# A hybrid encoder block on eight cores: the recurrence's gate products from split halves, query latents and left branch between the first gates, first inputs in more pieces

## The chip, the cores and the metric

The kernel runs on all 8 cores of one Trainium2 chip, as one program with different data. The cores don't talk to each other: each computes 64 of the 512 tokens' output and, for that, its own copy of whatever needs all 512 tokens. The metric is the device time of the slowest core in microseconds (us). TensorE is written PE here, VectorE DVE, ScalarE ACT, GpSimd POOL, SyncE SP. SP issues every load.

## The reference

One encoder block on x (512 tokens by 1024 features, float32): two token mixers in parallel, merged by gates, then a feed-forward network. Cut to what the change touches, `rglru_bidir` and what surrounds it:

```python
h = rmsnorm(x, norm1_g);  proj = h @ w_in
# proj holds q_a (256), kv_a (128), k_rope (32), lru_x (512), lru_y (512), 2 x 1024 gate logits
xc = sum(xp[:, j:j + s, :] * conv_w[j] for j in range(4)) + conv_b        # of lru_x
xb = xc.reshape(b, s, 4, 128)
r = sigmoid(einsum('bsnc,rncd->rbsnd', xb, w_r) + b_r)                     # r: 2 directions
i = sigmoid(einsum('bsnc,rncd->rbsnd', xb, w_i) + b_i)
a = exp(-8 * r * softplus(-lam));  u = i * xc * sqrt(1 - a * a)
rec = scan_forward(a[0], u[0]) + scan_backward(a[1], u[1])
rec = (gelu(lru_y) * rec) @ w_o_lru
attn = mla_mixer(q_a, kv_a, k_rope, ...) @ w_o_attn
x = x + (sigmoid(g1) * attn + sigmoid(g2) * rec) @ w_out
x = x + (silu(h2 @ w_gate) * (h2 @ w_up)) @ w_down;  out = rmsnorm(x, final_g)     # h2 = rmsnorm(x)
```

## The kernel before

Every engine has its own program, written out by hand; semaphores alone order them (`wait_ge`, `then_inc`). The order of the work on an engine is the order of the code in its block.

PE runs these stages. **Input product** (`lru_in_by`): lru_x for all 512 tokens, kept with features on partitions. The operands are split: `x_hl` holds x as a high and a low half in the reduced float32 type (`F32R`), `w_hi` and `w_lo` the weights; the product is high*high, high*low and low*high. ACT makes the high halves by a copy, DVE the low ones by a subtraction. The eight 128-feature blocks of x lie in four weight units of two blocks each (`lx[0]` to `lx[3]`, names `LX`). In between come the sums of squares (L1054) and, two steps later, the broadcast of the norm (L1061), which needs `diag` from DVE. **Latents** (`latents`, L1087): keys, values and rope of all tokens, from the unsplit `x_all`. **First gate products** (`lru_gates(0)` to `lru_gates(3)`, L1077): one pair is a direction and one of four 128-feature blocks; each pair has two products of 128 by 128 weights `gw` with 128 by 512 of `xc`, in plain float32. **Own rows** (`rows_by`, L1101): query latents QA, left branch LY, later the gate logits GA and GR, of the core's 64 tokens. Then transposes, the query, gate pairs 4 to 7 with GA between them, attention, the merge and the feed-forward network.

Between the input product and the first gate products, DVE writes the normed lru_x into `xs` (`scaled`, L800), POOL fills the few columns that reach over a block of 64 tokens (`halo`, L475 to L481), ACT does the convolution's first tap (`tap`, L577), and DVE the other three (`conv`, L809); the result is `xc`. After the products, ACT does two tanh and an exp and a tanh for each pair (`gates`, L593 and L597). Then come the roots, and DVE the recurrences. ACT then has a row of work without which PE can't go on: `qaT`, `y_tm`, the roots, `latT`, the query, pair 4, `q_bd`.

Loads are of 1 MB, in the order of `LOADS`, into 21 slots (`RING`); a slot's next load waits until PE has used the one before (`native_used`). Eight slots (`LATE`) lie where the split input stood.

## Time and profile before

| | |
|---|---|
| time, median of 3 runs | 204.73 us (204.42 to 205.71) |
| time of the profiled execution | 204.46 us |
| its span, slowest core (first to last instruction) | 202.7 us |
| spans of the 8 cores | 201.0 to 202.7 us |
| PE, DVE, ACT, POOL busy | 95%, 38%, 38%, 13% of the span |
| mean granted clock of PE | 0.87 |

The profile is of one execution. The span ends with the last instruction of the slowest core; 1.8 us of the execution's time lie outside of it. Times in the text are microseconds from the span's start.

### The profile page before, as it was taken

The page shows a single profiled execution, that of the slowest core. Times are in us where ns is not written, and L with a number is a line of the kernel's source. Part 1 is how long each engine was busy: PE and PEld are TensorE (multiplying, and loading weights), DVE is VectorE, ACT ScalarE, POOL GpSimd, SP SyncE. Part 2 cuts the span into 40 slices and gives each one's busy share as a digit, 9 for nine tenths or more (in the row PEclk, how much of TensorE's full clock was granted, in tenths as well). Part 3 has the DMA queues.
Part 4 walks back from the last instruction along what each step waited for, and adds up shares of the span by engine and source line. Part 5 has one row for each costly group of instructions (what it writes and reads, how often), then busy time and mean ns, then how long its engine had stood idle before and what let it go on. Part 6 is the DMA issues. An engine that isn't in the chain of part 4 may idle for free.

```text
span 202.7 us, 2417 instructions; the slowest of 8 cores (201.0 to 202.7 us)
## 1 busy us (share of the span) xinstructions
PE 192.4 (95%) x930; PEld 100.8 (50%) x930; DVE 77.7 (38%) x154; ACT 78.0 (38%) x135; POOL 27.1 (13%) x64
## 2 busy tenths in 40 slices
PE   8859999999999999999999998999999999999991
PEld 8648788995475343232953432333233334774320
DVE  0556757796121999349994202000101000001102
ACT  3448971337985997597521011030101000120001
POOL 6022001374501223001120000000000000000000
PEclk9998889988888988888899899898898888888899
DMA  4899999999999999999999999999999999999301
GB/s 98 260 357 321 337 335 348 325 346 331 343 335 359 322 346 349 322 341 346 320 330 352 333 348 319 338 348 342 338 344 333 349 341 310 354 349 258 125 0 52
DMA packets 9664, 62.34 MB, mean 308 GB/s; under 512 B 1202, under 2 KB 1330, under 8 KB 2612
## 3 DMA queue, kind: packets, MB, share of 16 engines
q1 hardware_dynamic: 9652, 62.19, 91.4%
q8 instruction: 7, 0.11, 0.2%
q14 instruction: 5, 0.04, 0.1%
HBM read 61.92 MB, written 0.26 MB: 307 GB/s over the span
## 4 chain that ended last, share of the span: by engine, by line
PE 77%; DMA 7%; ACT 6%; DVE 5%; SPq 2%; issue 1%; POOL 0%; DVEq 0%; ACTq 0%
PE ps L1246 22%; PE ps L1101 15%; PE ps L1267 11%; DMA raw<-in_wts 7%; PE ps L1077 6%; PE ps L1011 6%; PE ps L1087 5%; PE ps L1198 2%; PE ps L1188 2%; PE ps L1217 1%; PE ps L1186 1%; PE ps L1113 1%; DVE w_lo L724 1%; ACT lru L603 1%; SPq L414 1%
## 5 line engine op out<-in xcount | busy, mean ns | idle before, releaser
L1246 PE MATMUL ps<-late,mix 128*64 128x512 f32 (+2 forms) x144 | 23.1, 478 | 0.2 <-DVE mix L955 0.2
L1011 PE MATMUL ps<-x_hl,w_hi 128*128 128x512 f32 x64 | 20.4, 417 | 0.9 <-ACT w_hi L553 0.9
L1077 PE MATMUL ps<-xc,gw 128*128 128x512 f32 x32 | 17.6, 694 | 0.0
L1246 PEld LDWEIGHTS ps<-late,mix 128*64 128x64 f32 x144 | 10.5, 153 | 11.5 <-issue 9.8
L1011 PE MATMUL ps<-x_hl,w_lo 128*128 128x512 f32 x32 | 12.8, 431 | 2.4 <-DVE w_lo L724 2.4
L1011 PEld LDWEIGHTS ps<-x_hl,w_hi 128*128 128x128 f32 x64 | 13.2, 207 | 3.6 <-issue 1.0
L707 ACT ACTIVATE s_buf<-ps,st 128x512 f32<-128x512 f32 (+1 forms) x3 | 2.0, 652 | 29.8 <-PE ps L1246 29.8
L1101 PE MATMUL ps<-late,xg 128*64 128x512 f32 x48 | 12.7, 672 | 0.0
L597 ACT ACTIVATE lru<-lru,dec 128x512 f32<-128x512 f32 x16 | 12.2, 817 | 0.0
L593 ACT ACTIVATE lru<-ps,hb 128x512 f32<-128x512 f32 x16 | 10.4, 691 | 2.7 <-PE ps L1077 2.7
L1101 PE MATMUL ps<-raw,xg 128*64 128x128 f32 (+2 forms) x80 | 11.0, 435 | 0.0
L1077 PEld LDWEIGHTS ps<-xc,gw 128*128 128x128 f32 x32 | 6.6, 218 | 7.9 <-issue 7.9
L489 POOL TENSOR_TENSOR lru<-lru,cst 128x8 f32<-128x8 f32 x8 | 5.7, 716 | 33.4 <-DVE lru L839 33.4
L449 POOL TENSOR_TENSOR st<-st,nhalf 128x4 f32<-128x4 f32 (+1 forms) x4 | 3.2, 798 | 51.5 <-DVE st L959 25.4
L1087 PE MATMUL ps<-raw,lru 128*128 128x160 f32 x64 | 10.0, 324 | 0.0
L1087 PEld LDWEIGHTS ps<-raw,lru 128*128 128x128 f32 x64 | 9.9, 210 | 0.1
L809 DVE SCALAR_TENSOR_TENSOR xc<-xs,prm,xc 128x512 f32<-128x512 f32 x12 | 9.1, 757 | 1.7 <-ACT xc L577 1.4
L832 DVE SCALAR_TENSOR_TENSOR lru<-lru,xc 128x512 f32<-128x512 f32 x8 | 5.4, 690 | 9.6 <-ACT lru L593 9.6
L1011 PEld LDWEIGHTS ps<-x_hl,w_lo 128*128 128x128 f32 x32 | 6.6, 206 | 4.6 <-DVE w_lo L724 3.4
L1246 PE MATMUL ps<-lru,mix 128*64 128x512 f32 x32 | 8.6, 666 | 0.0
L1267 PE MATMUL ps<-raw,mix 128*64 128x512 f32 x32 | 8.6, 699 | 0.0
L738 DVE SCALAR_TENSOR_TENSOR x_hl<-raw,prm,x_hl 128x512 fp32r<-128x512 f32 x8 | 5.9, 772 | 6.8 <-ACT x_hl L543 6.8
(207 smaller groups left out, 279.0 us busy)
## 6 DMA issues: line engine op xcount, KB each, us to landing
late<-in_wts SPq DMA_DIRECT2D x22, 1024.0 KB, 21.4
raw<-in_wts SPq DMA_DIRECT2D x18, 1024.0 KB, 19.2
lru<-in_wts SPq DMA_DIRECT2D x6, 1024.0 KB, 18.4
gw<-in_wts SPq DMA_DIRECT2D x2, 1024.0 KB, 20.2
xc<-in_wts SPq DMA_DIRECT2D x2, 1024.0 KB, 22.2
xs<-in_wts SPq DMA_DIRECT2D x2, 1024.0 KB, 22.7
small<-in_w_small SPq DMA_DIRECT2D x1, 1280.0 KB, 23.2
raw<-in_xp SPq DMA_DIRECT2D x1, 1024.0 KB, 11.3
```

What stands on the lines that cost most here:

```text
L489: nc.gpsimd.tensor_tensor(a, a, mask[:, 2 + pair // NB, :], ALU.mult).then_inc(reset_ready, 1)
L593: nc.scalar.activation(dst, src, ACT.Tanh, scale=0.5, bias=hb[:, 2 * NB * part + pair:2 * NB * part + pair + 1]).then_inc(th_ready, 1)
L597: nc.scalar.activation(dst, thr, f, scale=dec[:, k, pair:pair + 1], bias=dec[:, k, pair:pair + 1]).then_inc(ex_ready, 1)
L738: nc.vector.scalar_tensor_tensor(x_hl[:, k, 1, :], src, par("g1", k), x_hl[:, k, 0, :].bitcast(F32), ALU.mult, ALU.subtract).then_inc(x_re ...
L809: ins = nc.vector.scalar_tensor_tensor(dst, xs[:, n, :, j:j + OWN], par("cw", NB * j + n), dst, ALU.mult, ALU.add)
L832: nc.vector.scalar_tensor_tensor(thi, thi, 1.0, x_n, ALU.add, ALU.mult).then_inc(v_ready, 1)
L1011: return mm(ps[:, n, :], unit(u, 2)[w][:, i, P * n:P * n + P], x_hl[:, k, x, :], start=start, stop=stop)
L1077: mm(ps[:, gate_bank(pair, part), :], gw[:, d, part, n, :], xc[:, n, :], start=True, stop=True).then_inc(gate_done, 1)
L1087: ins = mm(dst, x_all[:, k, tok], w_kv[:, k, :], start=not k, stop=k == KD - 1)
L1101: ins = mm(ps[OWN * side:OWN * side + OWN, bank, 0:width], lhs, raw_slot(l)[:, col:col + width], start=not i and not n, stop=i == count - ...
L1246: ins = mm(ps[OWN * side:OWN * side + OWN, bank, at:at + width], h2T[:, j // 2, j % 2, :], raw_slot(l)[:, col:col + width], start=not j, s ...
L1267: ins = mm(ps[OWN * side:OWN * side + OWN, B_DN, :], aT[c % 2][:, i, n, :], raw_slot(l)[:, col:col + 512], start=False, stop=c == LAST and ...
```

## The change

The gate products use the split that the input product has: ACT copies `gw` into `gw_hi` and `xc` into `xc_hi` (rounded to the reduced type), POOL subtracts `gw_hi` from `gw` (`weights_low`, one instruction of 1024 columns per direction), DVE subtracts `xc_hi` from `xc` (`xc_low`). Each product becomes three: high*low, low*high, high*high. Two load slots (`GATE_HALVES`) hold the new halves, and so become free for loads only after the last gate product; the ring keeps its 21 slots in another order. On PE, QA moves ahead of pair 0, and the two halves of LY stand behind pair 0 and pair 1. On ACT, the query latents' copy and square stand ahead of the first tanh. The last four x blocks and the last two weight units come as two loads each, and PE, ACT and DVE take up the input product in finer steps. The core of the diff:

```diff
+GW_HIGH, XC_HIGH = (1, 3), (2, 4, 5, 6)
-X_PIECES = ((0, 1), (1, 1), (2, 2), (4, 4))
-W_PIECES = ((0, 512), (512, 512), (1024, 1024))
+X_PIECES = ((0, 1), (1, 1), (2, 2), (4, 2), (6, 2))
+W_PIECES = ((0, 0, 512), (0, 512, 512), (0, 1024, 1024), (3, 0, 1024), (3, 1024, 1024))
-FIRST_HOMES = [0, 1, 2, 3, *LATE]
-RING = [4, 5, 0, 1, 2, 3, *LATE[:2], OLD_GATES, OLD_XC, *LATE[2:4], OLD_LRU[0], OLD_XS, OLD_LRU[1], *LATE[4:6],
-        *OLD_LRU[2:], *LATE[6:]]
+GATE_HALVES = LATE[6:]
+FIRST_HOMES = [0, 1, 2, 3, *LATE[:6]]
+RING = [4, 5, 0, 1, 2, 3, *LATE[:2], OLD_GATES, *GATE_HALVES, OLD_XC, *LATE[2:4], OLD_LRU[0], OLD_XS, OLD_LRU[1],
+        *LATE[4:6], *OLD_LRU[2:]]
...
 @block.gpsimd
+            def weights_low(d):
+                pool.wait_ge(gate_high, GW_HIGH[d])
+                nc.gpsimd.tensor_tensor(gw_lo[:, d, :, :, :], gw[:, d, :, :, :], gw_hi[:, d, :, :, :].bitcast(F32),
+                                        ALU.subtract).then_inc(gw_low, 1)
             for n in range(NB):
+                if n == 3:
+                    weights_low(0)
                 pool.wait_ge(xl_ready, n + 1)
...
+            weights_low(1)
             pool.wait_ge(small_in, 16)
...
 @block.scalar
+            def weights_high(d):
+                act.wait_ge(g_in, 16)
+                nc.scalar.activation(gw_hi[:, d, :, :, :], gw[:, d, :, :, :], ACT.Copy).then_inc(gate_high, 1)
+            def input_high(n):
+                act.wait_ge(xc_ready, n + 1)
+                nc.scalar.activation(xc_hi[:, n, :], xc[:, n, :], ACT.Copy).then_inc(gate_high, 1)
             tap(0)
             tap(1)
+            unit_used(act, UNITS_OF["LX"][2])
+            unit_used(act, UNITS_OF["LX"][3])
+            weights_high(0)
+            input_high(0)
+            weights_high(1)
             tap(2)
+            input_high(1)
             tap(3)
...
             for t in range(NT):
                 latent_norm(t)
+            input_high(2)
+            native_done(act, "QA", 0)
+            nc.scalar.activation(q_tm, ps[:, B_Q, 0:P], ACT.Copy).then_inc(qtm_ready, 1)
+            act.wait_ge(qtm_ready, 1)
+            nc.scalar.activation(q_sq, q_tm, ACT.Square, accum_out=stat(QSS)).then_inc(qsq_ready, 1)
+            input_high(3)
             gates(0)
...
 @block.vector
+            def xc_low(n):
+                dve.wait_ge(gate_high, XC_HIGH[n])
+                nc.vector.tensor_tensor(xc_lo[:, n, :], xc[:, n, :], xc_hi[:, n, :].bitcast(F32),
+                                        ALU.subtract).then_inc(xc_split, 1)
             scaled(0)
             scaled(1)
+            scaled(2)
             conv(0)
-            scaled(2)
+            scaled(3)
             conv(1)
-            scaled(3)
+            xc_low(0)
             conv(2)
+            xc_low(1)
             conv(3)
+            xc_low(2)
+            xc_low(3)
...
 @block.tensor
-                    mm(ps[:, gate_bank(pair, part), :], gw[:, d, part, n, :], xc[:, n, :], start=True,
-                       stop=True).then_inc(gate_done, 1)
+                    bank = ps[:, gate_bank(pair, part), :]
+                    mm(bank, gw_hi[:, d, part, n, :], xc_lo[:, n, :], start=True, stop=False)
+                    mm(bank, gw_lo[:, d, part, n, :], xc_hi[:, n, :], start=False, stop=False)
+                    mm(bank, gw_hi[:, d, part, n, :], xc_hi[:, n, :], start=False, stop=True).then_inc(gate_done, 1)
...
+            pe.wait_ge(rdup_ready, 2)
+            pe.wait_ge(xg_ready, 2)
+            rows_by("QA", 0, [x_g1[:, k, :] for k in range(KD)], B_Q, P, 1)
             lru_gates(0)
+            pe.wait_ge(bc_ready, 1)
+            x_rows_by("LY", 0, 256, 2)
             lru_gates(1)
+            x_rows_by("LY", 1, 256, 2)
             lru_gates(2)
             lru_gates(3)
-            pe.wait_ge(rdup_ready, 1)
-            pe.wait_ge(xg_ready, 2)
-            rows_by("QA", 0, [x_g1[:, k, :] for k in range(KD)], B_Q, P, 1)
-            pe.wait_ge(bc_ready, 1)
-            for i in range(2):
-                x_rows_by("LY", i, 256, 2)
```

In the program order, PE goes from the last latents (L1087) straight to the first pair before the change:

```order
L1087 MATMUL ps<-raw,lru 128x160 [waits x_full,raw_in4]
L1087 MATMUL ps<-raw,lru 128x160 x31
L1077 MATMUL ps<-xc,gw 128x512 [waits xc_ready,xl_ready,g_in]
L1077 MATMUL ps<-xc,gw 128x512
L1077 MATMUL ps<-xc,gw 128x512 [waits xc_ready,xl_ready,g_in]
```

PE at the same place after the change, where L1144 are the latents, L1158 the own rows (here QA) and L1133 to L1135 the three parts of a gate product:

```order
L1144 MATMUL ps<-raw,lru 128x160 [waits x_full,raw_in4]
L1144 MATMUL ps<-raw,lru 128x160 x31
L1158 MATMUL ps<-raw,xg 64x128 [waits raw_in5,xg_ready,rdup_ready]
L1158 MATMUL ps<-raw,xg 64x128 x15
L1133 MATMUL ps<-xc_lo,gw_hi 128x512 [waits gw_low,xc_split,xl_ready]
L1134 MATMUL ps<-xc_hi,gw_lo 128x512
L1135 MATMUL ps<-xc_hi,gw_hi 128x512
```

QA now stands between the latents and pair 0, and pair 0 waits for the halves of POOL and DVE instead of for `xc`.

POOL before the change, from the end of the third feature block's halo to the copies behind the fourth:

```order
L481 TENSOR_TENSOR xs<-xs,cst 128x1
L475 TENSOR_TENSOR xs<-xs,cst 128x7x2 [waits xl_ready]
L477 TENSOR_TENSOR xs<-xs,cst 128x2
L479 TENSOR_TENSOR xs<-xs,cst 128x7
L481 TENSOR_TENSOR xs<-xs,cst 128x1
L494 COPY small<-small 128x256 [waits small_in]
```

POOL after it (the halo's lines are now L491 to L497):

```order
L497 TENSOR_TENSOR xs<-xs,cst 128x1
L483 TENSOR_TENSOR gw_lo<-gw,gw_hi 128x1024 [waits gate_high]
L491 TENSOR_TENSOR xs<-xs,cst 128x7x2 [waits xl_ready]
L493 TENSOR_TENSOR xs<-xs,cst 128x2
L495 TENSOR_TENSOR xs<-xs,cst 128x7
L497 TENSOR_TENSOR xs<-xs,cst 128x1
L483 TENSOR_TENSOR gw_lo<-gw,gw_hi 128x1024 [waits gate_high]
L511 COPY small<-small 128x256 [waits small_in]
```

One subtraction of 1024 columns stands ahead of the fourth halo, the other behind it.

ACT before the change, from the norm's copy (L573) over the four taps (L577) and the latents' squares (L612) to the first tanh (L593):

```order
L573 ACTIVATE rstd_bc<-ps 128x512 [waits bc_done]
L577 ACTIVATE xc<-xs,prm 128x512 [waits halo_ready] x4
L612 ACTIVATE mix,st<-ps,st 128x128 [waits kv_done] x2
L612 ACTIVATE mix,st<-ps,st 128x128 [waits native_used] x2
L593 ACTIVATE lru<-ps,hb 128x512 [waits gate_done,dec_ready,hb_ready]
```

ACT after it, from behind the second tap (the taps are L587 now, the latents' squares L638, the query latents L645 and L647) up to the last row ahead of the first tanh:

```order
L618 ACTIVATE gw_hi<-gw 128x1024 [waits g_in,w_used3,w_used2]
L623 ACTIVATE xc_hi<-xc 128x512 [waits xc_ready]
L618 ACTIVATE gw_hi<-gw 128x1024 [waits g_in]
L587 ACTIVATE xc<-xs,prm 128x512 [waits halo_ready]
L623 ACTIVATE xc_hi<-xc 128x512 [waits xc_ready]
L587 ACTIVATE xc<-xs,prm 128x512 [waits halo_ready]
L638 ACTIVATE mix,st<-ps,st 128x128 [waits kv_done] x2
L638 ACTIVATE mix,st<-ps,st 128x128 [waits native_used] x2
L623 ACTIVATE xc_hi<-xc 128x512 [waits xc_ready]
L645 ACTIVATE gate<-ps 128x128 [waits native_used]
L647 ACTIVATE gate,st<-gate 128x128 [waits qtm_ready]
L623 ACTIVATE xc_hi<-xc 128x512 [waits xc_ready]
```

The first tanh now stands behind the last of the four convolutions (`xc_ready` of block 3), where it stood behind the first pair's products alone.

## Rows read from the trace of the kernel before

**Rows 1.** The page: span and busy time of the engines.

```profile
span 202.7 us, 2417 instructions; the slowest of 8 cores (201.0 to 202.7 us)
...
PE 192.4 (95%) x930; PEld 100.8 (50%) x930; DVE 77.7 (38%) x154; ACT 78.0 (38%) x135; POOL 27.1 (13%) x64
```

**Rows 2.** The chain that ended last: start, length, what.

```profile
22.13 6.56 PE ps L1011 x24
...
36.71 9.84 PE ps L1087 x64
46.55 8.40 PE ps L1077 x16
54.95 6.46 PE ps L1101 x64
...
190.36 7.49 PE ps L1267 x32
```

**Rows 3.** Busy time in a stretch: PE, PEld, DVE, ACT, POOL; clock, DMA, GB/s.

```profile
22.20:28.50 6.30, 6.30 (x24) 5.25 (x25) 4.45 (x5) 6.30 (x10) 0.00 (x0) 0.81 1.00 329
```

**Rows 4.** Timeline of PE: start, length, instruction, idle time before it.

```profile
15.18 0.55 PE L1011 MATMUL ps<-x_hl,w_lo 128*128 128x512 f32 x1 [2.07 <-DVE w_lo L724]
...
74.27 1.35 PE L1169 MATMUL ps<-q_bd,small 128*128 128x128 f32 x8 [0.16 <-ACT q_bd L657]
```

**Rows 5.** Timeline of ACT, same columns.

```profile
6.55 0.63 ACT L553 ACTIVATE w_hi<-raw 128x512 fp32r<-128x512 f32 x1 [0.95 <-DMA raw<-in_wp]
...
12.81 1.06 ACT L532 ACTIVATE w_hi<-raw 128x1024 fp32r<-128x1024 f32 x1
...
36.17 1.52 ACT L577 ACTIVATE xc<-xs,prm 128x512 f32<-128x512 f32 x2 [1.66 <-POOL xs L481]
...
47.72 0.69 ACT L593 ACTIVATE lru<-ps,hb 128x512 f32<-128x512 f32 x1 [0.33 <-PE ps L1077]
48.69 0.69 ACT L593 ACTIVATE lru<-ps,hb 128x512 f32<-128x512 f32 x1 [0.28 <-PE ps L1077]
...
57.92 1.55 ACT L597 ACTIVATE lru<-lru,dec 128x512 f32<-128x512 f32 x2
...
62.92 0.52 ACT L632 ACTIVATE qaT<-ps,prm 128x64 f32<-128x64 f32 x2 [2.85 <-PE ps L1144]
```

**Rows 6.** Timeline of DVE, same columns.

```profile
29.73 0.16 DVE L773 TENSOR_SCALAR st<-ps 128x4 f32<-128x4 f32 x1 [1.87 <-PE ps L1054]
...
31.12 0.88 DVE L781 TENSOR_SCALAR mix<-eye,st 128x128 f32<-128x128 f32 x4 [0.51 <-POOL st L449]
...
34.61 1.29 DVE L800 TENSOR_TENSOR xs<-ps,rstd_bc 128x512 f32<-128x512 f32 x2 [0.33 <-ACT rstd_bc L573]
37.02 2.33 DVE L809 SCALAR_TENSOR_TENSOR xc<-xs,prm,xc 128x512 f32<-128x512 f32 x3 [1.12 <-ACT xc L577]
...
74.53 0.19 DVE L848 COPY hs<-lru 128x64 f32<-128x64 f32 x1
...
76.22 1.45 DVE L846 TENSOR_TENSOR_SCAN lru<-lru 128x512 f32<-128x512 f32 x1 [0.17 <-POOL lru L489]
77.70 0.54 DVE L848 COPY hs<-lru 128x64 f32<-128x64 f32 x1
```

**Rows 7.** Timeline of POOL, same columns.

```profile
15.39 0.61 POOL L464 TENSOR_TENSOR xg<-raw,prm 128x256 f32<-128x256 f32 x1 [2.27 <-DMA raw<-in_xp]
15.97 0.85 POOL L467 TENSOR_SCALAR x_own<-raw 128x256 f32<-128x256 f32 x1
...
50.91 0.32 POOL L508 TENSOR_TENSOR s_buf<-rstd_bc 128x64 f32<-128x64 f32 x1
...
76.69 1.51 POOL L519 TENSOR_TENSOR gate<-gate,y 128x256 f32<-128x256 f32 x1
```

**Rows 8.** The last load: its issue on SP's queue, and its time to landing.

```profile
156.95 7.26 SPq L405 DMA_DIRECT2D lru<-in_wts  x2
```

**Rows 9.** DMA issues: line engine op xcount, KB each, us to landing.

```profile
lru<-in_wts SPq DMA_DIRECT2D x2, 512.0 KB, 31.4
```

More of the change, by code:

```diff
@@ L236, in build @@
         x_in = [sem(f"x_in{i}") for i in range(len(X_PIECES))]
-        first_in = [sem(f"first_in{i}") for i in range(2)]
-        last_in = [sem(f"last_in{i}") for i in range(2)]
+        w_in = [sem("w_in0"), sem("w_in1"), raw_in[SLOT[0]], sem("w_in3"), raw_in[SLOT[3]]]
         first_half, first_ready = sem("first_half"), sem("first_ready")
@@ L372, in load @@
                 if last is None:
[L373 removed]
+                    if slot in GATE_HALVES:
+                        sync.wait_ge(gate_done, 4 * NB)
+                    elif slot in LATE:
                         unit_used(sync, UNITS_OF["LX"][2])
@@ L460, in _ @@
             for i in range(2):
-                for p in ((0, 1, 2), (3,))[i]:
+                for p in ((0, 1, 2), (3, 4))[i]:
                     pool.wait_ge(x_in[p], 16)
@@ L527, in _, with w_high @@
             own_rstd = stat(RDUP + NT - 1)
-            def hi(*units):
-                for u in units:
-                    unit_free(act, u)
-                    nc.scalar.activation(w_part(u, 0), unit_raw(u), ACT.Copy).then_inc(w_half, 1)
-            def hi_next(n):
-                n = max(n, 0)
-                hi(*range(state[0], state[0] + n))
-                state[0] += n
-            state = [0]
+            def w_high(u, at, n, piece, done):
+                act.wait_ge(w_in[piece], 16)
+                nc.scalar.activation(w_part(u, 0)[:, at:at + n], unit_raw(u)[:, at:at + n], ACT.Copy).then_inc(done, 1)
             def x_hi(k):
@@ L550, in _ @@
                 x_hi(i)
-                act.wait_ge(first_in[i], 16)
-                cols = slice(512 * i, 512 * i + 512)
-                nc.scalar.activation(w_part(0, 0)[:, cols], unit_raw(0)[:, cols], ACT.Copy).then_inc(
-                    (first_half, w_half)[i], 1)
-            state[0] = 1
+                w_high(0, 512 * i, 512, i, (first_half, w_half)[i])
             x_hi(2)
             x_hi(3)
-            hi_next(1)
-            for k in range(4, KD):
-                x_hi(k)
-            hi_next(2)
+            for i in range(2):
+                w_high(1, 512 * i, 512, 2, (first_half, w_half)[i])
+            x_hi(4)
+            x_hi(5)
+            w_high(2, 0, 1024, 3, w_half)
+            x_hi(6)
+            x_hi(7)
+            w_high(3, 0, 1024, 4, w_half)
             act.wait_ge(sp_step, 1)
@@ L1020, in _ @@
                 mm(ps[:, B_SS, 0:P], ones[:, :], ones[:, :], start=True, stop=True)
-            for i in range(2):
-                pe.wait_ge(x_high, i + 1)
-                pe.wait_ge((first_half, w_half)[i], 1)
-                for n in range(NB):
-                    lru_in_by(lx[0], i, n, 0, 0, start=not i)
-                pe.wait_ge(x_ready, i + 1)
-                for n in range(NB):
-                    lru_in_by(lx[0], i, n, 0, 1)
-                pe.wait_ge((first_ready, w_ready)[i], 1)
-                for n in range(NB):
-                    ins = lru_in_by(lx[0], i, n, 1, 0)
-            used(ins, lx[0])
-            ready(lx[1])
-            for i in range(2):
-                pe.wait_ge(x_ready, 3 + i)
-                for n in range(NB):
-                    ins = lru_in(lx[1], i, n)
-            used(ins, lx[1])
+            for u in range(2):
+                for i in range(2):
+                    pe.wait_ge(x_high, 2 * u + i + 1)
+                    pe.wait_ge((first_half, w_half)[i], u + 1)
+                    for n in range(NB):
+                        lru_in_by(lx[u], i, n, 0, 0, start=not u and not i)
+                    pe.wait_ge(x_ready, 2 * u + i + 1)
+                    for n in range(NB):
+                        lru_in_by(lx[u], i, n, 0, 1)
+                    if not u:
+                        pe.wait_ge((first_ready, w_ready)[i], u + 1)
+                        for n in range(NB):
+                            ins = lru_in_by(lx[u], i, n, 1, 0)
+                if u:
+                    for i in range(2):
+                        pe.wait_ge((first_ready, w_ready)[i], u + 1)
+                        for n in range(NB):
+                            ins = lru_in_by(lx[u], i, n, 1, 0)
+                used(ins, lx[u])
+            pe.wait_ge(w_half, 3)
+            pe.wait_ge(x_ready, 6)
+            for i in range(2):
+                for x in range(2):
+                    for n in range(NB):
+                        lru_in_by(lx[2], i, n, 0, x)
             for u in lx[2:]:
@@ L1042, in _ @@
             for n in range(NB):
-                for u in lx[2:]:
-                    for i in range(2):
-                        ins = lru_in(u, i, n, stop=u == lx[3] and i == 1)
-                        if n == NB - 1 and i == 1 and u == lx[2]:
-                            used(ins, u)
+                for i in range(2):
+                    ins = lru_in_by(lx[2], i, n, 1, 0)
+                if n == NB - 1:
+                    used(ins, lx[2])
+                for i in range(2):
+                    ins = lru_in(lx[3], i, n, stop=i == 1)
                 if n < NB - 1:
```

93 lines of the change are left out of this document (48 added, 45 removed).

## The prediction

> **What bounds the kernel now.** I read the page's busy times first, then the chain that ended last, then the timelines of the engines around the change. PE is busy 95% of a span of 202.7 us [rows 1], and the chain runs through it from 22.13 to 197.85, its last product [rows 2]. So a microsecond of PE work that goes, with nothing else late, comes off the end. The limits to that are two. One is the loads: the last is issued in two halves between 156.95 and 164.21 [rows 8], and these take 31.4 us to land [rows 9], so the first half is there at about 188.4 and the second a few us behind, by 192. PE's last four loads take 7.49 us [rows 2], half a load 0.94, so with the last half in hand at 192 PE could end at 193. It ends at 197.85. The loads leave room for some 5 us and are no bound for a smaller change; for the same reason the new order of slots, which delays some issues, costs nothing until it delays the last landing by as much.
>
> The other limit is ACT. ACT waited 2.85 us for PE ahead of `qaT` at 62.92 [rows 5]; from there the chain runs through ACT as far as `q_bd`, for which PE's L1169 at 74.27 waited 0.16 us [rows 4]. PE and ACT arrive at this place together. Work taken from PE ahead of 74 comes off the end only as far as ACT's chain gets earlier too. This is what the sum below turns on.
>
> **The input product.** A multiplication of the split kind takes 6.30 / 24 = 0.2625 us at a clock of 0.81 [rows 3]. PE's second unit starts at 15.18, held 2.07 us by the low half of its weights [rows 4]. After the change its first products need only the high half of 512 columns: its weights are there at 12.81, the copy takes 0.63 [rows 5], so PE starts at about 13.5. From there it has 72 multiplications, 18.9 us. It reaches those that need the last weights after 40 of them, at 24.0, later than the 22.13 at which the last halves were ready before [rows 2]; so it doesn't wait for them. The two small groups in between cost what they cost before: from 22.13 to the latents' 36.71 are 14.58 us, 48 multiplications make 12.6, which leaves 1.98. One wait is new. From the sums of squares to `diag` DVE needs from 29.73 to 32.00 [rows 6]; PE covered that with 12 multiplications, 3.15 us, and has 8 now, 2.1, so it stands for some 0.3 (0 to 1). The latents start at 13.5 + 18.9 + 2.0 + 0.3 = 34.7 in place of 36.71: 2.0 us earlier. If the smaller loads land no earlier than the large ones did, this still holds, since PE's queue is full until 24.0.
>
> **The convolution starts only 0.6 earlier.** The sums of squares end after 56 multiplications, at 13.5 + 14.7 + 0.9 = 29.1; DVE takes its step at 29.3 in place of 29.73. From that step to `scaled` at 34.61 are 4.9 us of which 0.33 were a wait for ACT's copy [rows 6]; that wait goes. `scaled` starts at 34.0, tap 0 at 35.6, tap 1 ends at 37.1, the first convolution runs from 36.4 to 38.75 (2.33 us [rows 6]).
>
> **The new halves.** Four instructions per kind, and where they lie: ACT's two copies of 1024 columns at 1.06 and four of 512 at 0.63 [rows 5] are 4.6 us, most of it while ACT waits for convolutions anyway. DVE's four subtractions of 512 columns take 0.65 each (`scaled`, 1.29 / 2 [rows 6]), two of them ahead of the last convolution. POOL's two have no row of their size. An add of 64 columns takes 0.32, a product of 256 takes 0.61 [rows 7]; that slope, 1.5 ns per column, gives 1.8 us for 1024. Upper bounds: in proportion to the 0.61, 2.4; to the scaling of 256 in 0.85, 3.4; to L519's 1.51, 6.0 [rows 7].
>
> A POOL operation also keeps DVE from its own. L519 was issued at 76.69, could begin only when DVE's scan ended at 77.67, and ended at 78.20; DVE's next copy, at 77.70, then took 0.54 where its like takes 0.19 [rows 6, 7]. So each waits for the other, for 0.35 us here, of 256 columns. In proportion the hold of 1024 columns is 1.4 us; if it is the whole operation, 1.8. I take 1.8, since the row shows the copy ending with POOL's operation, and keep 1.4.
>
> The Trainium skill says the same of the mechanism, in "SBUF — State Buffer", section Who interferes with whom: a GpSimd operation and a VectorE operation with two SBUF inputs share a port pair that the first takes for its whole instruction. It speaks against putting `weights_low` beside the convolutions; by it the hold is 1.8 rather than 1.4, as I took it.
>
> With that, DVE's queue goes: the first hold begins when the first convolution's last step ends, 38.75, until 40.55; `scaled(3)` reads PSUM and goes beside it (to 39.4), the second convolution waits: 40.55 to 42.9. The second hold: 42.9 to 44.7. Then the first `xc_low` to 45.35, third convolution 47.7, second `xc_low` 48.35, fourth convolution 50.7. ACT's last `xc_hi` ends at 51.35, and behind it stands the first tanh: 51.4. Before, it started at 47.72 [rows 5]. This is the new wait: ACT's tanh of pair 0, and with it everything ACT does until `q_bd`, stands behind the fourth convolution.
>
> **ACT's chain decides.** From 47.72 to 59.47 ACT did four pairs and the latents, with 0.28 us idle for PE in it (the 0.33 before 47.72 lies ahead) [rows 5]: some 11.3 of work when it finds all products ready, which it now does. 51.4 + 11.3 = 62.7. The query latents' copy and square (0.7) already stand ahead of it, so `qaT` starts at 62.7 in place of 62.92, 0.2 earlier, and L1169 at 74.05.
>
> PE, meanwhile: latents 34.7 + 9.84 = 44.5, QA and LY 6.46 [rows 2], four pairs of 6 multiplications 6.3, 57.3; transposes and pair 4 to some 60.4. Then it waits about 3 us for ACT. The four pairs took 8.40 before, 1.05 per product [rows 2], and take 0.79 now; those 2.1 us saved and the 2.0 of the input product end in that wait. Pairs 4 and 5 end in it as well. Pairs 6 and 7 come after L1169, where PE is the bound: four products at 0.26 saved are 1.05. The rest is unchanged and moves with PE.
>
> **The sum.** 0.2 + 1.05 = 1.25, say 1.3 us. The profiled execution took 204.46, 0.27 below the median of the three runs, 204.73. Forecast on the median: 203.4.
>
> **Rivals.** *The holds cost DVE nothing*, because POOL falls into gaps or lets DVE through. The convolutions then end at 47.8 and the first tanh comes at 48.4, `qaT` at 59.7, 3.2 earlier; with 1.05 behind, 4.3 us: 200.4. For it: POOL's small operations beside DVE cost DVE nothing that the rows show. Against it: the copy of 0.54. With holds of 1.4 the tanh comes at 50.6, and the gain is 2.1: 202.6.
>
> *The work saved comes back in full*: holds of 2.4 us, the whole of an operation in proportion to the 0.61. The first costs 1.75, the second 2.4, tanh at 52.55, `qaT` at 63.85, 0.9 late; with 1.05 behind: 204.6, no change. The row at 64 columns speaks for the smaller slope.
>
> The Trainium skill, "GPSIMD Engine Reference", section 3.1 Elementwise — side-by-side cycle accounting, has about 2.6 cycles per element for an add of two inputs; at its 1.2 GHz an estimate from that page is 2.2 us for 1024 columns. That is near this rival rather than the forecast, and by it the time would be about 204.2; the 0.61 for 256 columns is close to the page's figure, the 64 columns' 0.32 leave both open.
>
> *Slower*: POOL's subtraction is slow, as the scaling of 256 columns in 0.85 is (3.4 us per 1024) or worse. The place is DVE's queue between the first and the third convolution; the holds cost 2.75 + 3.4, tanh at 54.55, `qaT` at 65.85, 2.9 late; less 1.05: 206.6. It decides from holds of about 2.5 us on, where the tanh comes 1 us later than the PE savings behind can pay. At 6.0 us per hold it would be near 212. Against it: L464 is the same kind of operation (two inputs, a subtraction for a product) and took 0.61.
>
> *The change doesn't do what it says* in its first part if the pieces land late; then 2.0 us of PE's lead go, but they end in the wait for ACT anyway, so only the convolution's 0.6 are lost: 204.0, inside the range.
>
> **How the numbers follow.** Forecast, holds from 1.3 to 2.2, pieces as said: 0.46, own range 202.3 to 204.2. No holds: 0.25. Comes back: 0.13. Slower: 0.16. About 1% (2 us) is what a measurement of this kernel can tell from no change. Faster by over 1%, below 202.7: the no-hold case and a third of the forecast, 0.40. Slower by over 1% is above 206.8: half of the slow case and a few hundredths for what I have not seen, 0.13; within 1%: 0.47. The range takes in the no-hold case and the near end of the slow one: 200.3 to 206.3.
>
> **What the changed profile would show.** Right: the latents (L1144) start near 34.7; the second convolution starts about 1 us after `scaled(3)`, at 40.5, and there are two holes or stretched operations in DVE of 1.4 to 1.8 us beside L483; L483 takes about 1.8, or more by DVE's operation that it waits for; the first tanh comes at about 51 and not at 47 or earlier; `qaT` at 62 to 63; PE idles some 3 us ahead of the transposes of `y_tm`; from L1169 on all is earlier by the same 0.2, and by 1.3 after pair 7; the last load lands where it did. Wrong: a first tanh at 48.5 (no holds, 200.4), at 54 or later (slow POOL, 206.6), or PE idle for loads anywhere behind pair 7.

## The result, and the profile after

| | before | after |
|---|---|---|
| time, median (range) of 22 runs each | 204.99 us (202.60 to 205.99) | 205.81 us (203.76 to 208.02) |
| ratio after / before, 95% interval | | 1.0063 [1.0034, 1.0093] |
| time and span of the profiled execution | 204.46, 202.7 us | 205.51, 203.7 us |

The kernel got slower by 0.6%, where 0.6% faster was forecast. The time lies inside the range that went with the forecast (200.3 to 206.3 us); the direction is the wrong one. Comparisons leave out executions in which the cores of a die were disturbed.

The page's first rows (span; busy time, share of the span, count), beside [rows 1]:

```profile
span 203.7 us, 2468 instructions; the slowest of 8 cores (197.0 to 203.7 us)
...
PE 187.0 (92%) x946; PEld 101.6 (50%) x946; DVE 84.2 (41%) x159; ACT 81.8 (40%) x142; POOL 33.4 (16%) x66
```

PE has 5.4 us less to do on the slowest core and the span is 1 us longer. The cores, which were alike before (201.0 to 202.7), are 6.7 us apart. The view of the cores, span and mean granted clock:

```profile
core 2: 199.4 us, clock 0.897
core 3: 199.2 us, clock 0.888
core 4: 203.7 us, clock 0.892
core 5: 197.0 us, clock 0.912
```

Their mean is 200.2, before 201.8: the mean core gained 1.6 us and the slowest lost 1.0. So the question is what one core does that the others don't. PE's timeline of the slowest core, core 4 (start, length, instruction, idle time before it), answers to [rows 2, 4]:

```profile
35.04 1.25 PE L1144 MATMUL ps<-raw,lru 128*128 128x160 f32 x8
...
63.96 0.44 PE L1205 MATMUL ps<-eye,s_buf 128*128 128x128 f32 x2 [2.60 <-ACT s_buf L664]
...
74.38 1.16 PE L1226 MATMUL ps<-q_bd,small 128*128 128x128 f32 x8 [1.20 <-ACT q_bd L685]
...
142.02 2.08 PE L1335 MATMUL ps<-mix,eye 128*128 128x512 f32 x2 [2.71 <-DMA gf_rows<-in_gf]
144.03 2.07 PE L1336 MATMUL ps<-gf_rows 2*128 2x512 f32 x2
```

The latents and the product behind `q_bd` are within 0.4 us of where the prediction put them (34.7, 74.05), and its wait of some 3 us for ACT is there with 2.60. The fourth row it didn't speak of. `gf_rows` is a load of 5 KB (the feed-forward network's gain, as rows), used by PE in the first feed-forward chunk behind `pe.wait_ge(gf_in, 16)`. The same place before the change, on core 0, had no wait:

```profile
142.69 1.34 PE L1278 MATMUL ps<-mix,eye 128*128 128x512 f32 x2
143.96 1.33 PE L1279 MATMUL ps<-gf_rows 2*128 2x512 f32 x2
```

The chain that ended last on core 4 (start, length, what) runs through this load; before, the chain had only PE's products at this place:

```profile
112.78 0.33 SPq L419
113.16 28.82 DMA gf_rows<-in_gf
142.02 2.08 PE ps L1335 x2
```

The 5 KB take 28.8 us to land, since they stand on SP's queue behind 1 MB weight loads. When they land is set by that stream and not by when they are issued: the issue came at 111.1 to 113.3 on the eight cores, where it had come at 114.3 to 115.5, but the load took 27 to 29 us, where it had taken 24 to 26. Before, it landed at 139.1 to 140.3 and PE came for it at 141.1 to 142.7, 1.0 to 3.5 us later. After, it landed at 138.5 to 142.0; PE comes earlier and waits 0.6, 1.5, 0.1, 0.4, 2.7, 1.2, 1.4 and 2.5 us on cores 0 to 7.

Behind the wait stands the second half of the loss. The same two products take 2.08 us in place of 1.34: the clock has fallen. Core 4 in stretches (busy times of PE, PEld, DVE, ACT, POOL; granted clock, share and GB/s of DMA):

```profile
127.00:141.00 14.00, 12.31 (x52) 3.92 (x50) 0.91 (x2) 1.97 (x2) 0.56 (x1) 0.88 1.00 340
141.00:152.00 11.00, 9.98 (x20) 2.75 (x22) 0.00 (x0) 0.60 (x1) 0.00 (x0) 0.53 1.00 345
152.00:165.00 13.00, 13.00 (x56) 4.21 (x54) 0.69 (x1) 0.69 (x1) 0.00 (x0) 0.87 1.00 345
```

The granted clock is 0.53 on average between 141 and 152 (0.5, 1.2 GHz, for 10.2 us from 141.6 on); before, core 0 had 0.90 there. Such a stretch stood at this place on cores 4 (10.2 us), 1 (6.8), 0, 6 and 7 (3.4 each) and on none of the eight before. From the wait's end to the end of PE's last product core 4 took 56.9 us; before, all cores took 54.4 to 55.2 for the same work. So 2.7 us for the wait and about 2 for the clock are what core 4 loses here.

### The profile page after: what moved, and what is told of

Its sections match the earlier page's. It is cut to its first block, busy times and chain, and to the rows that moved or that the text cites. A ratio compares the mean times of both kernels' runs of the same rounds, so it can differ in the third digit from the quotient of the medians.

```text
span 203.7 us, 2468 instructions; the slowest of 8 cores (197.0 to 203.7 us)
## 1 busy us (share of the span) xinstructions
PE 187.0 (92%) x946; PEld 101.6 (50%) x946; DVE 84.2 (41%) x159; ACT 81.8 (40%) x142; POOL 33.4 (16%) x66
## 4 chain that ended last, share of the span: by engine, by line
PE 45%; DMA 21%; ACT 14%; DVE 13%; SPq 2%; issue 2%; POOL 1%; DVEq 0%; ACTq 0%; POOLq 0%
PE ps L1303 15%; DMA gf_rows<-in_gf 14%; PE ps L1324 10%; PE ps L1158 7%; DMA raw<-in_wp 7%; DVE xc L845 5%; ACT lru L607 4%; ACT lru L603 2%; ACT lru L576 2%; PE ps L1245 2%; PE ps L1255 2%; DVE xc_lo L856 2%; PE ps L1243 1%; DVE lru L802 1%; PE ps L1170 1%
## 5 line engine op out<-in xcount | busy, mean ns | idle before, releaser
L1303 PE MATMUL ps<-late,mix 128*64 128x128 f32 (+2 forms) x144 | 21.4, 447 | 0.0
L1057 PE MATMUL ps<-x_hl,w_hi 128*128 128x512 f32 x64 | 17.9, 415 | 0.3 <-ACT w_hi L549 0.3
L1158 PE MATMUL ps<-late,xg 128*64 128x512 f32 x48 | 12.0, 636 | 0.0
L1158 PE MATMUL ps<-raw,xg 128*64 128x128 f32 (+2 forms) x80 | 10.5, 411 | 0.9 <-ACT y L673 0.9
L845 DVE SCALAR_TENSOR_TENSOR xc<-xs,prm,xc 128x512 f32<-128x512 f32 x12 | 10.7, 891 | 0.8 <-ACT xc L587 0.5
L1303 PE MATMUL ps<-lru,mix 128*64 128x512 f32 x32 | 10.2, 769 | 0.0
L1021 DVE COPY mix<-ps 128x512 f32<-128x512 f32 (+1 forms) x2 | 1.2, 624 | 21.6 <-PE ps L1274 21.6
L603 ACT ACTIVATE lru<-ps,hb 128x512 f32<-128x512 f32 x16 | 10.2, 693 | 0.0
L1057 PE MATMUL ps<-x_hl,w_lo 128*128 128x512 f32 x32 | 10.0, 421 | 0.0
L1144 PE MATMUL ps<-raw,lru 128*128 128x160 f32 x64 | 9.7, 317 | 0.0
L1144 PEld LDWEIGHTS ps<-raw,lru 128*128 128x128 f32 x64 | 9.6, 204 | 0.1
L1013 DVE SCALAR_TENSOR_TENSOR s_buf<-ps,st,s_buf 128x512 f32<-128x512 f32 (+1 forms) x2 | 1.4, 684 | 17.6 <-PE ps L1303 17.6
L553 ACT ACTIVATE x_hl<-raw,prm 128x512 fp32r<-128x512 f32 x8 | 5.5, 718 | 6.6 <-DMA raw<-in_xp 6.6
L741 ACT ACTIVATE small<-ps 128x512 f32<-128x512 f32 x1 | 0.6, 597 | 17.9 <-PE ps L1324 17.9
## 6 DMA issues: line engine op xcount, KB each, us to landing
raw<-in_wp SPq DMA_DIRECT2D x3, 512.0 KB, 10.2
```

Of the source, the lines that this page charges most:

```text
L553: nc.scalar.activation(x_hl[:, k, 0, :], raw_slot(X_LOADS[k // 4])[:, SEQ * (k % 4):SEQ * (k % 4) + SEQ], ACT.Copy, scale=par("g1", k)).th ...
L603: nc.scalar.activation(dst, src, ACT.Tanh, scale=0.5, bias=hb[:, 2 * NB * part + pair:2 * NB * part + pair + 1]).then_inc(th_ready, 1)
L845: ins = nc.vector.scalar_tensor_tensor(dst, xs[:, n, :, j:j + OWN], par("cw", NB * j + n), dst, ALU.mult, ALU.add)
L1057: return mm(ps[:, n, :], unit(u, 2)[w][:, i, P * n:P * n + P], x_hl[:, k, x, :], start=start, stop=stop)
L1144: ins = mm(dst, x_all[:, k, tok], w_kv[:, k, :], start=not k, stop=k == KD - 1)
L1158: ins = mm(ps[OWN * side:OWN * side + OWN, bank, 0:width], lhs, raw_slot(l)[:, col:col + width], start=not i and not n, stop=i == count - ...
```

## The experiments

**Theory A**: the small load is the cause. Where PE reaches its first use before it has landed, PE waits, and the clock falls behind the wait; the core on which that is worst sets the time. **Theory B**: the spread and the low clock come from the new waits further ahead or by chance, and the small load doesn't matter. The experiments ran on four chips, here chips 1 to 4; each ran the kernel before as well. The chips differ: on chips 1 and 2 most cores stand at a granted clock of 0.81 from the first gates to 165 us, and on those PE reaches the load's use at 144.7 or later; on chip 3 some cores stay at 1 and some at 0.81; chip 4 behaves as the chip of the first comparison (the result above), between 0.81 and 1 by turns (mean 0.87 to 0.91).

### Chip 1: the small load early or late

e1 and e2 issue the load near 9 us, in the kernel after and in the kernel before; e3 issues it two weight loads later in the kernel before. In e1 and e2 the later issue is left out.

```diff
 sync.dma_start(small[:, 512:3072], w_small).then_inc(small_in, 16)
+sync.dma_start(gf_rows[:, :], gf_d).then_inc(gf_in, 16)          # e1, e2
 ...
-                if l == NATIVE_OF["FD0"][0]:
+                if l == NATIVE_OF["FD0"][2]:                      # e3
                     sync.dma_start(gf_rows[:, :], gf_d).then_inc(gf_in, 16)
```

> The changed kernel, but the 5 KB load of gf_rows is issued behind the load of small, at about 9 us, in place of among the feed-forward weights at 113. Theory A (the small load): the change gains some 2.5 us up to the merge, and loses them because PE now reaches its first use of gf_rows before it lands, and runs at half its clock behind that wait on some cores. Then this kernel has no wait at L1335 and no half-clock stretch near 141, its slowest core's span is 200.5 to 201.5, and its time 0.985 to 0.993 of the kernel before. Theory B (scatter): the half-clock stretches come from PE's waits earlier, ahead of y_tm, or from chance, and make the slowest core slow wherever gf_rows is loaded. Then half-clock stretches near 141 stay and the time is 1.003 to 1.009 of before, as with the change.

> The kernel before, with the load of gf_rows moved to the same early place. In the kernel before it lands some 2.5 us ahead of its use. Both theories: 0.997 to 1.003. If it is faster by 1% or more, the early load has a worth of its own that has nothing to do with the change.

> The kernel before, with the load of gf_rows issued two loads later, so that it lands at about 146 and PE, at its use by 142.7, waits some 3 to 4 us. Theory A: the wait, and behind it half-clock stretches on some cores; the time is 1.015 to 1.035 of before, with the cores' spans further apart than the 1.7 us of before. If the clock plays no part: the wait alone, the same on all cores, at most 1.018. Theory B says nothing of where the wait is and expects no more than the wait.

Measured against the kernel before on that chip (208.5 us): e1 0.986 [0.981, 0.991], e2 1.001 [0.997, 1.006], e3 1.028 [1.022, 1.033]. e2 says that before the change the late load cost the slowest core nothing on this chip. e3 makes the loss in the kernel before. In its profile PE waited on two cores, those whose clock was higher; PE's first use on core 2, and two of its stretches:

```profile
144.92 2.08 PE L1278 MATMUL ps<-mix,eye 128*128 128x512 f32 x2 [6.64 <-DMA gf_rows<-in_gf]
```

```profile
127.00:141.00 14.00, 11.28 (x44) 3.25 (x40) 0.75 (x1) 1.97 (x2) 0.00 (x0) 0.81 1.00 349
141.00:152.00 11.00, 7.08 (x12) 2.00 (x14) 0.00 (x0) 0.60 (x1) 0.00 (x0) 0.50 1.00 347
```

and the cores of that execution:

```profile
core 2: 211.0 us, clock 0.873
core 3: 210.5 us, clock 0.884
core 4: 205.4 us, clock 0.855
```

The cores with the higher clock ended 5 us behind the others, which got there at 148.7 to 149.3 and waited for nothing. That is theory A. e1's gain, though, proved nothing yet: whether the unchanged kernel was also faster there had to be seen.

### Chip 1 and chip 2: the kernel after again, and the holds

e4 moves the second `weights_low` on POOL behind the rope keys, so that DVE's third convolution isn't held; the load stays late. e5 is the kernel after, unchanged. e6 is e1 again. e7 is e6 with plain float32 gate products and without the halves, all else of the change kept. e8 is e6 with e4's move, and with the first pair's tanh and exp on ACT ahead of the last `xc_hi` and the query latents.

```diff
-            weights_low(1)
             pool.wait_ge(small_in, 16)
 ...
+            weights_low(1)                                        # e4, e8: behind the rope keys
```

```diff
-mm(bank, gw_hi[:, d, part, n, :], xc_lo[:, n, :], start=True, stop=False)
-mm(bank, gw_lo[:, d, part, n, :], xc_hi[:, n, :], start=False, stop=False)
-mm(bank, gw_hi[:, d, part, n, :], xc_hi[:, n, :], start=False, stop=True).then_inc(gate_done, 1)
+mm(bank, gw[:, d, part, n, :], xc[:, n, :], start=True, stop=True).then_inc(gate_done, 1)   # e7
```

> The changed kernel, with POOL's second subtraction of the gate weights (needed only by pair 4) moved behind the rope of the keys, out of the way of the convolutions; gf_rows stays late. The first tanh comes some 2 us earlier, at 49.7 instead of 51.8, and the merge with it. Theory A: PE waits for gf_rows by as much longer, and the time stays at 1.000 to 1.010 of before. Theory B: nothing stands against the gain, and the time is 2 us below the changed kernel's, 0.993 to 1.0 of before.

> The changed kernel as it is, beside its variants on one chip. Theory A: its slowest cores are those that reach L1335 ahead of gf_rows (by about 140 to 142). If PE's clock on this chip is near 0.85 nearly everywhere, PE comes at 145 and later, nothing waits, and the time is as with gf_rows early: 0.985 to 0.99 of before. If many cores run at 0.89, as in the changed kernel's first profile, they wait, and the time is 1.003 to 1.009. Theory B: 1.003 to 1.009 at either clock.

> The changed kernel with gf_rows loaded at about 9 us, now beside the changed kernel itself. Theory A: where the changed kernel waits at L1335 on its slowest cores, this one is 1 to 2% faster than it; where it doesn't wait, the two are the same within 0.4%. Theory B: the same within 0.4% in either case.

> The changed kernel with gf_rows early, and without the split: each gate product is one product of gw and xc in plain float32 again, ACT's, DVE's and POOL's new halves are left out; the order on PE, the moved query latents, the pieces and the slots stay. If the split is what gains, this loses it: four products behind L1226 cost 1.05 us more, and the time is 1 to 1.5 us above the kernel with the split. If ACT's chain decides, as the prediction has it, the first tanh comes at 48.5 to 49 instead of 51, qaT at 61 to 62, L1226 up to 1 us earlier, which pays for the 1.05 us: the same as with the split within 0.4%.

> The changed kernel with gf_rows early, POOL's second subtraction moved behind the keys' rope, and ACT's first tanh ahead of the last xc_hi and of the query latents' copy. First tanh at 48.5 to 49, qaT at 60 to 61, PE's wait ahead of y_tm 1 us or less, L1226 2 us earlier than with the change; theory A: time 1 to 2 us below the changed kernel with gf_rows early, 0.975 to 0.985 of before. If something behind takes it back (the last loads, which land at 190 to 193), no more than 0.986.

Measured: e4 0.986 [0.980, 0.992] on chip 1; on chip 2 (before: 207.9 us) e5 0.986 [0.982, 0.990], e6 0.985 [0.980, 0.989], e7 0.997 [0.994, 1.000], e8 0.987 [0.982, 0.991].

e5 is the surprise: the very kernel that lost 0.6% gains 1.4% here. PE's first use of the load on e5's core 4, and the stretch around it:

```profile
145.58 1.34 PE L1335 MATMUL ps<-mix,eye 128*128 128x512 f32 x2
```

```profile
141.00:152.00 11.00, 11.00 (x38) 3.21 (x36) 0.75 (x1) 0.60 (x1) 0.00 (x0) 0.81 0.99 344
```

With the clock at 0.81 PE comes for the load at 145.2 to 146.3, it landed at 140.9 to 143.0 on the eight cores, nothing waits, and the eight cores end within 1.2 us (202.6 to 203.8). Early or late then makes no difference, as A says (e5 and e6). B doesn't explain why a late load is harmless here and not there.

e7 came out as the first of its two expectations, and by more: on this chip the split products are worth 1.2% (0.985 to 0.997), where 0.5 to 0.7% was put down for them. Without the split and at a clock of 0.81, PE and not ACT sets when the work after the gates starts: in e7's profile PE has no wait ahead of the transposes of `s_buf`, where e6, on the same chip with the split, waits 1.1 us for ACT and core 4 after had 2.60. e4 takes the hold out as meant: the first tanh comes at 49.21 in its slowest core, 51.84 in e5's. `qaT` comes only 0.8 earlier (62.25 for 63.05), since ACT now waits for PE's gate products in between (0.99 us ahead of the second pair). Its 0.986 is what neither theory had put down (1.000 to 1.010 and 0.993 to 1.0): both reckoned with a kernel after that loses, and in e4's profile no core waits for the load (it landed at 140.4 to 141.7, PE came at 144.7 to 145.4). e8 missed as well: no better than e6. In its profile the moved subtraction now holds PE itself, 0.71 us ahead of pair 4. What the holds are worth at this clock is less than the half per cent that these ratios leave open.

### Chip 3: the load later still

e9 issues the small load three weight loads later in the kernel after (`FD0[3]` in place of `FD0[0]`), so that every core has to wait for it, at any clock. e10 is the kernel after, e11 is e1's.

> The kernel after, with the small load gf_rows issued three weight loads later, so that it lands some 8 to 9 us later, near 149 to 151 us. Theory A (the small load sets the time wherever TensorE reaches its first use before it has landed, and the clock falls behind the wait): TensorE waits at L1335 on every core, about 4 us where the clock was 0.85 (it gets there at 145 to 146) and 7 us or more where it was higher (142 or sooner); behind a wait of over 2.5 us there is a stretch at a granted clock of 0.5, and the time is up by more than the wait: 3 to 9 us above the kernel after in this call, ratio to before 1.00 to 1.04. Theory B (the loss comes from half-clock stretches that fall by chance, whatever the small load does): the weight loads that follow take up a wait of a few us, no half-clock stretch stands behind it more often than elsewhere, and the time is within 1.5 us of the kernel after in this call.

> The kernel after, unchanged, beside the others of this call. Both theories: on a chip whose clock stands at 0.85 TensorE reaches L1335 at 145 us or later, gf_rows has landed by 142, nothing waits, ratio to before 0.985. Theory A on a chip whose clock stands at 0.87 or more: cores that get there before 141 us wait for gf_rows, those that wait more than 2 us have a half-clock stretch behind it and end last, ratio 1.000 to 1.010. Theory B: the ratio is 0.985 to 1.01 without regard to that wait.

> The kernel after, with gf_rows loaded near 9 us instead of near 113 us. Theory A: no core waits at L1335 and none has a half-clock stretch behind it; ratio to before 0.980 to 0.990 on a chip with a clock of 0.85 (as the kernel after in this call, within 0.3 per cent) and 0.985 to 0.995 on one of a higher clock, where it is 0.8 to 2 per cent below the kernel after. Theory B: the same as the kernel after in this call on either kind of chip.

Medians: e9 216.66 us, e10 209.14, e11 208.74, before 207.66 (199.87 to 209.47). No ratio stands here, since the cores of this chip stood at different clocks from one execution to the next; it is read core by core. In e9 all eight cores waited, 5.1 to 15.4 us, and all eight had a stretch at 0.5 there, of 10.2 to 20.5 us. Core 2 of e9, at 0.81 until then:

```profile
152.09 2.08 PE L1335 MATMUL ps<-mix,eye 128*128 128x512 f32 x2 [6.27 <-DMA gf_rows<-in_gf]
```

```profile
127.00:141.00 14.00, 13.55 (x54) 4.53 (x56) 1.45 (x5) 2.69 (x4) 0.56 (x1) 0.81 1.01 346
141.00:152.00 11.00, 4.82 (x20) 1.21 (x16) 0.75 (x1) 0.00 (x0) 0.00 (x0) 0.75 0.98 339
152.00:165.00 13.00, 12.91 (x32) 3.69 (x34) 0.00 (x0) 0.60 (x1) 0.00 (x0) 0.62 0.99 342
```

It ended at 214.9; cores at 0.81 that didn't wait ended at 202.7 to 205.6 (e11, cores 4 to 7). So the wait and what comes with it cost 9 us or more, 6.3 of them the wait. e10 shows both sides in one execution: cores 0 to 5, at a clock near 1, got to the load 5.4 to 7.3 us early and had 10.2 to 13.7 us at 0.5; cores 6 and 7, at 0.81 by then, had neither.

But there the loss was small, against what was put down for A: e10's cores 0 to 5 ended at 197.2 to 199.3, ahead of cores 6 and 7 (203.2 and 202.6) and not last, and e11's cores 0 to 3, with the load early and no wait at it, ended at 196.6 to 199.6, hardly sooner. What takes the gain there, by e11's trace, is the weight loads. PE on core 0 of e11, late in the feed-forward network:

```profile
179.10 1.94 PE L1322 MATMUL ps<-xs,s_buf 128*64 128x512 f32 x8 [1.81 <-DMA xs<-in_wts]
182.71 1.94 PE L1322 MATMUL ps<-lru,s_buf 128*64 128x512 f32 x8 [1.20 <-DMA lru<-in_wts]
```

At a clock of 1 PE waits 0.8 to 1.9 us seven times for the last loads, so it has time to make up for an earlier wait. By these runs the wait for the small load shows most on cores between the two clocks, where neither PE's own work nor the loads hide it.

### Chip 4: the first comparison's case

What was open: whether the early load takes the loss away where it arose. On the fourth chip, whose clock behaves as in the first comparison, the kernel after (e12) and the same with the early load (e13) ran side by side.

> The kernel after, unchanged, beside the kernel with the early small load. On cores whose granted clock moves between 0.81 and 1 from 95 us on (mean 0.87 to 0.91, as in the profiled execution of the kernel after) TensorE reaches L1335 near 140 us and waits 0 to 3 us for gf_rows; on cores that stay at 1 it gets there near 134 and waits 5 to 7 us; on cores at 0.81 throughout it comes at 145 and waits for nothing. Theory A: the ratio to before is 1.000 to 1.010 where the cores are of the first kind, 0.985 where they are of the third. Theory B: the same, without a link to the wait.

> The kernel after with gf_rows loaded near 9 us. Theory A: on cores of the first kind (clock between 0.81 and 1 by turns) nothing waits at L1335, no half-clock stretch stands there, and the time is 0.5 to 1.5 per cent below the kernel after in this call; on cores of the third kind the two agree within 0.3 per cent. On cores that stay at 1 the loads set the end and early or late differ by 1 us at most. Theory B: the same time as the kernel after in this call on every kind.

| chip 4, compared runs | time, median (range) | ratio to before | span of the 8 cores, mean | slowest core, mean |
|---|---|---|---|---|
| before, 13 of 17 | 204.16 us (203.51 to 204.88) | | 201.3 (standard deviation 1.1) | 202.4 |
| e12, after, 5 of 12 | 204.11 us (202.47 to 205.29) | 0.998 [0.994, 1.002] | 200.3 (1.3) | 202.1 |
| e13, load early, 6 of 6 | 201.98 us (201.85 to 202.55) | 0.989 [0.987, 0.992] | 199.3 (0.7) | 200.3 |

One load of 5 KB that is issued earlier takes 0.8% off the ratio and 2.1 us off the median, and brings the cores of these runs within 3.1 us of one another (197.7 to 200.8), where they lay 5.4 us apart (198.1 to 203.5). In e12's profile core 4 waited again:

```profile
142.00 2.08 PE L1335 MATMUL ps<-mix,eye 128*128 128x512 f32 x2 [2.04 <-DMA gf_rows<-in_gf]
```

with 6.8 us at 0.5 from there on, and was the slowest by 2.4 us (202.9). Core 3 waited as long (2.1 us), had no such stretch and ended at 200.5. In e13 no core waited; core 5, its slowest (200.2), at the same place and in the stretch behind it:

```profile
141.01 1.34 PE L1333 MATMUL ps<-mix,eye 128*128 128x512 f32 x2
```

```profile
141.00:152.00 11.00, 11.00 (x41) 3.43 (x40) 0.75 (x1) 0.79 (x2) 0.00 (x0) 0.85 1.00 348
```

That settles it for A: the wait for the small load makes the loss. e13 is also the version that beats both kernels: 1.1% under the one before, on a chip where the change as made brought nothing that can be told from no change.

## Why the prediction was wrong

Means over the eight cores of a profile each, in us; the forecast is the shift against before. PE's end is the end of its last product:

| | before | forecast | after | e13 |
|---|---|---|---|---|
| latents start | 36.2 | -2.0 | 34.1 (-2.1) | 34.4 |
| first tanh | 47.3 | +3.7 | 50.8 (+3.5) | 51.0 |
| `qaT` | 62.5 | -0.2 | 62.1 (-0.4) | 62.2 |
| L1169, now L1226 | 73.9 | -0.2 | 73.5 (-0.4) | 73.6 |
| probabilities' transposes (L1113, now L1170) | 95.8 | -1.3 | 92.8 (-3.0) | 92.9 |
| first use of `gf_rows` | 142.1 | -1.3 | 140.4 (-1.7) | 139.9 |
| PE's end | 197.0 | -1.3 | 195.4 (-1.6) | 194.8 |
| slowest core's span | 202.7 | -1.3 | 203.7 (+1.0) | 200.2 |

**The step that failed** is the one on the loads: "The loads leave room for some 5 us and are no bound for a smaller change; for the same reason the new order of slots, which delays some issues, costs nothing until it delays the last landing by as much." I read it from the last load alone. There was room at the end of the stream, but a 5 KB load in its middle had 1.0 to 3.5 us of slack, and with PE 1 to 2 us earlier that is used up on some cores. What stood ahead of it in its queue decided, not its size: 28.8 us to land, [rows 9] has 31.4 for half a megabyte. The Trainium skill, "DMA: Bandwidth & Descriptors", section Queues, rings and completion order, says that each transfer engine takes up its descriptors in ring order; the trace agrees (28.8 us for 5 KB behind the weights, 20 to 22 in e13 behind the first loads). The new slots took from the slack as well. SP's loads into the slots of the split input, before (core 0) and after (core 4):

```profile
36.79 4.49 SPq L409 DMA_DIRECT2D late<-in_wts  x8
```

```profile
35.28 3.39 SPq L419 DMA_DIRECT2D late<-in_wts  x6
```

There were eight, and there are six, as two of the slots hold the halves. So two loads fewer are under way when SP next finds no free slot (no issue from 73.2 to 78.9; before, none from 74.2 to 80.0), and the queue runs short. Two stretches of core 4 after the change, from L1226 to behind pair 7, and on to the probabilities:

```profile
74.40:82.20 7.80, 7.80 (x38) 4.15 (x38) 7.36 (x17) 6.48 (x11) 2.63 (x3) 0.98 0.82 281
82.20:95.00 12.80, 12.50 (x40) 4.23 (x40) 8.83 (x21) 10.92 (x20) 0.72 (x1) 0.81 1.00 331
```

and the stretch of core 0 before that answers to the first:

```profile
74.30:84.40 10.10, 10.10 (x34) 3.87 (x34) 7.49 (x17) 6.75 (x11) 2.62 (x3) 0.81 1.00 344
```

281 in place of 344 GB/s for 7.8 us puts the stream 1.4 us behind, which fits the landing at up to 142.0 in place of 140.3. This is also where the cores part: from 74 to 95 us cores 0 to 7 moved 310, 309, 319, 330, 314, 330, 332 and 307 GB/s (before, 333 to 343 on all), and the small load landed at 139.9, 141.1, 140.1, 139.9, 142.0, 139.3, 138.5 and 141.9. The cores that fell least behind there, 3, 5 and 6, are among those that had it earliest, and 4 and 7 had it last. That the two missing slots are the reason is read from the order of issues; no run gives them back. The list of what would show the forecast wrong ended with PE idle for loads behind pair 7; that it is, though no case was worked out for it.

**The middle steps held**, one of them with some luck. The new wait for `diag` was put at 0.3 us and took 0.39 on core 4. DVE's holds were put at 1.8 us each. DVE's timeline on core 4 beside POOL's, answering to [rows 6, 7]:

```profile
36.49 2.36 DVE L845 SCALAR_TENSOR_TENSOR xc<-xs,prm,xc 128x512 f32<-128x512 f32 x3 [0.54 <-ACT xc L587]
...
39.37 3.83 DVE L845 SCALAR_TENSOR_TENSOR xc<-xs,prm,xc 128x512 f32<-128x512 f32 x3
43.12 2.85 DVE L856 TENSOR_TENSOR xc_lo<-xc,xc_hi 128x512 fp32r<-128x512 f32 x1
...
48.27 0.69 DVE L856 TENSOR_TENSOR xc_lo<-xc,xc_hi 128x512 fp32r<-128x512 f32 x1
```

```profile
38.19 2.88 POOL L483 TENSOR_TENSOR gw_lo<-gw,gw_hi 128x1024 fp32r<-128x1024 f32 x1 [0.86 <-ACT gw_hi L618]
...
42.58 2.83 POOL L483 TENSOR_TENSOR gw_lo<-gw,gw_hi 128x1024 fp32r<-128x1024 f32 x1
```

3.83 for 2.36 and 2.85 for 0.69 are holds of 1.5 and 2.2 us. Each is about what POOL's subtraction had left when DVE's operation began (41.07 less 39.37, and 45.41 less 43.12). Their sum, 3.6, is the forecast one by luck. The subtraction had been put at 1.8 from the slope of POOL's rows and was expected to hold DVE for all of that; it takes 2.37 (e4, with the second one in a place of its own), near the 2.4 of the rival that went in proportion, but begins before DVE's operation does. ACT's two rows that follow from the holds:

```profile
51.77 1.25 ACT L603 ACTIVATE lru<-ps,hb 128x512 f32<-128x512 f32 x2
...
62.98 0.56 ACT L660 ACTIVATE qaT<-ps,prm 128x64 f32<-128x64 f32 x2
```

The tanh was forecast at 51.4, `qaT` at 62.7, and PE's wait ahead of L1205 at some 3 us (2.60). The Trainium skill, "SBUF — State Buffer", section Who interferes with whom, has GpSimd and a VectorE operation with two SBUF inputs share a port pair for a whole instruction; the trace agrees, with `xc_lo` at 2.85 beside POOL's subtraction and 0.69 without it. The Trainium skill, "GPSIMD Engine Reference", section 3.1, from which I estimated 2.2 us for the subtraction, is nearer to the 2.37 of e4 than the 1.8 that I took.

**A term that was mis-sized**: the gate products of pairs 6 and 7, 1.05, stand for all that PE gains between L1226 and the probabilities. It gained 2.6. The rows above say why: the clock was 0.98 there up to 82.2 and 0.81 before. PE had waited 2.60 us for ACT ahead of this; that the wait gave it the higher clock is not shown. Where the clock is 0.81 all the way (e5) the same stretch takes 20.9 us against 22.0 before, which is the 1.05. Of the 3.0 us at the transposes e13 keeps 2.2 at PE's end. Without the wait for the small load the change is worth 2.2 us on a chip of the first comparison's kind (chip 4: 204.16 to 201.98). So the gain was forecast some 0.9 us too small. The wait that wasn't forecast took some 2 us of it on chip 4 (204.11 to 201.98); in the first comparison, if the gain without it was the same there, an estimate from both chips is 3 (from -2.2 to +0.8).

**The rivals**: none came. "Slower" came by another way than the one priced, with slow POOL operations; beside DVE they took 2.9 us each, but only 1.5 and 2.2 of it held DVE.

What stays open: when a wait is followed by the low clock. Of 20 cores that waited 2.0 us or more for this load, 19 had a stretch at 0.5 that began in the wait or behind it; of those that waited less, some had one (1.5 us: 6.8) and some not (1.2 us: none). The Trainium skill, "TensorE: Matmul & The Clock Gate", Part 1, has the engine's clock fall to half when it idles; the trace agrees where the wait is long, and leaves the short ones open. Why chips and cores differ in clock isn't told by any run here either.

## What to carry to other kernels

If PE gets earlier, look up the slack of every load that it still has to wait for, the small ones in the middle of the queue first: room at the end of the stream says nothing of them. A small load that is needed late and stands behind megabytes on its queue cost nothing when it was issued at the start (e2: 1.001), and that took away a risk of several microseconds. Compare the cores: a mean that falls beside a slowest core that rises means that something hits single cores.
